# A scan moved ahead of small sums, and its inputs stored and loaded from another queue

### Which function is being tuned?

```
h = modulate(rms_norm(x, norm1_g[i]), sh1, sc1)
u = h.reshape(B, L, 64 groups, 16)
bu_re = einsum("blgh,gph->blgp", u, bbar_re)      # bbar, abr, abi from a, b, log_step
bu_im = einsum("blgh,gph->blgp", u, bbar_im)
xr, xi = associative_scan(complex a * state + bu, axis=1)
y = einsum("ghp,blgp->blgh", c_re, xr) - einsum("ghp,blgp->blgh", c_im, xi)
y = gelu(y + d * h);  val, gate = split(y @ w_out);  mix = val * sigmoid(gate)
```

### What was edited?

VectorE's `back` is cut in two. In the pass with r = 3 the order was products(3), back products(2), back sums(2), scans(3); it is now products(3), back products(2), scans(3), back sums(2). In passes 1 and 2 the order stays. SP's queue stores tiles 0 to 3 of h, which had been 0 and 1, and GpSimd's queue tiles 4 to 7, which had been 2 to 7. `scan_g` of passes 2 and 3 is loaded ahead of the stores of h.

```
         sp.wait_ge(p.done, 2 * KD)
+        g(2)
+        g(3)
         for k in range(KT):
             sp.wait_ge(*NA.after(f"shift{k}"))
             store(sp, k)
         inputs(0)
+        for k in range(KT, 2 * KT):
+            sp.wait_ge(*NA.after(f"shift{k}"))
+            store(sp, k)
         tables(1)
         inputs(1)
-        g(2)
         inputs(2)
         sp.wait_ge(p.summed, p.total_done)
         tables(2)
         inputs(3)
         sp.wait_ge(prep.tz_out, 16 * STEP * PREP_PARTS)
-        g(3)
...
-        for k in range(KT, KD):
+        for k in range(2 * KT, KD):
             pool.wait_ge(*NA.after(f"shift{k}"))
             store(pool, k)
...
-        def back(r):
+        def back_products(r):
...
+        def back_sums(r):
+
             dve.wait_ge(*B.after("m3", r))
...
         for r in range(1, PASSES):
             products(r)
-            back(r - 1)
+            back_products(r - 1)
+            if r + 1 < PASSES:
+                back_sums(r - 1)
             scans(r)
-        back(PASSES - 1)
+        back_sums(PASSES - 2)
+        back_products(PASSES - 1)
+        back_sums(PASSES - 1)
```

### Where does the old version spend its time?

One profiled execution on the slowest core, in us unless ns is written; L12 is line 12 of the kernel. 1 busy time (PEld: TensorE's weight loads), 2 busy tenths in 40 slices (PEclk: granted clock), 3 DMA queues, 4 the chain that ended last, 5 costly groups with the idle time before them and its releaser, 6 DMA issues. The chain is left out here.

```text
span 1380.0 us, 20198 instructions; the slowest of 8 cores (1365.5 to 1380.0 us)
## 1 busy us (share of the span) xinstructions
PE 1255.0 (91%) x8002; PEld 1064.0 (77%) x8002; DVE 766.1 (56%) x1549; ACT 500.7 (36%) x999; POOL 81.6 (6%) x155
## 2 busy tenths in 40 slices
PE   4999998999896889999998989996869999999997
PEld 3877765777785657777776768876759999999997
DVE  3768864336675578787887666645851221252210
ACT  5423334554433234545466732237102211102111
POOL 0000000000000201222222100000000000000000
PEclk9999999999998999999999999998989999999999
DMA  9565640314566112322212786458985888888884
GB/s 281 144 206 154 233 151 19 118 47 153 169 220 209 45 42 72 96 63 83 81 50 68 236 286 187 144 181 222 263 315 187 285 293 282 288 297 277 295 289 150
DMA packets 79033, 247.75 MB, mean 180 GB/s; under 512 B 10198, under 2 KB 22358, under 8 KB 76760
## 3 DMA queue, kind: packets, MB, share of 16 engines
q1 hardware_dynamic: 69084, 216.04, 49.1%
q0 software_dynamic: 9856, 30.42, 6.9%
HBM read 222.83 MB, written 27.79 MB: 182 GB/s over the span
## 5 line engine op out<-in xcount | busy, mean ns | idle before, releaser
L228 PE MATMUL half<-hH,wH 128*128 128x512 f32 x576 | 241.0, 418 | 14.0 <-ACT diff_vT L530 5.5
L228 PE MATMUL half<-hH,wL 128*128 128x512 f32 x576 | 230.1, 399 | 0.0
L228 PE MATMUL half<-hL,wH 128*128 128x512 f32 x576 | 229.6, 399 | 0.0
L2585 PE MATMUL tail_acc<-tail_h,tail_ring 128*128 128x131 f32 (+1 forms) x1792 | 202.0, 274 | 0.0
L2585 PEld LDWEIGHTS tail_acc<-tail_h,tail_ring 128*128 128x128 f32 x1792 | 201.5, 190 | 0.0
L228 PEld LDWEIGHTS half<-hH,wH 128*128 128x128 f32 x576 | 111.6, 194 | 41.2 <-issue 20.2
L228 PEld LDWEIGHTS half<-hH,wL 128*128 128x128 f32 x576 | 111.1, 193 | 24.9
L228 PEld LDWEIGHTS half<-hL,wH 128*128 128x128 f32 x576 | 111.9, 194 | 22.4 <-issue 1.2
L2547 DVE TENSOR_TENSOR tail_scaled<-tail_acc,tail_rstd 128x131 f32<-128x131 f32 (+3 forms) x112 | 33.0, 294 | 125.6 <-PE tail_acc L2585 124.9
L2585 PE MATMUL tail_acc<-tail_g,tail_ring 128*128 128x128 f32 (+1 forms) x832 | 96.4, 275 | 0.0
L2585 PEld LDWEIGHTS tail_acc<-tail_g,tail_ring 128*128 128x128 f32 x832 | 94.7, 191 | 0.0
(11 more groups left out here) (396 smaller groups left out, 2107.0 us busy)
## 6 DMA issues: line engine op xcount, KB each, us to landing
tail_ring<-in_w_ffn_in SPq DMA_DIRECT2D x88, 512.0 KB, 5.1
y_mlstm<-in_w_ada SPq DMA_DIRECT2D x42, 512.0 KB, 6.2
w_stage<-in_w_in SPq DMA_DIRECT2D x36, 512.0 KB, 5.3
tail_ring<-in_w_ffn_out SPq DMA_DIRECT2D x32, 512.0 KB, 4.8
y_mem<-in_w_ada SPq DMA_DIRECT2D x30, 512.0 KB, 5.4
out_w_ada<-in_w_ada SPq DMA_DIRECT2D x24, 512.0 KB, 4.5
tail_ring<-in_conv_w_in SPq DMA_DIRECT2D x24, 512.0 KB, 5.3
tail_ring<-in_ssm_w_out SPq DMA_DIRECT2D x16, 512.0 KB, 11.7
```

The lines of the kernel that those rows point to most:

```text
L228: last = pe.matmul(bank(n, c0, c1), w[:, b, k * P:(k + 1) * P], s["rhs"](x, k)[:, c0:c1], start=(k == 0 and w is self.wH and x == 0), stop ...
L2585: last = pe.matmul(acc[t % NACC][:, s["c0"]:c1], ring[:, n % RING, j * P:(j + 1) * P], s["rhs"][:, k, s["c0"]:c1], start=(k == 0), stop=(k ...
```

### How fast was the old version?

| quantity | value |
|---|---|
| time, median of 3 | 1389.77 us (1378.32 to 1478.78) |
| profiled execution, its time | 1381.73 us |
| profiled execution, span of the slowest core | 1380.0 us |
| spans of the 8 cores | 1365.5 to 1380.0 us |
| TensorE matmul busy | 1255.0 us (91%) |
| VectorE busy | 766.1 us (56%) |
| ScalarE busy | 500.7 us (36%) |
| moved by DMA | 247.75 MB, mean 180 GB/s |

### Faster or slower?

Change in run time: -0.59%.

The changed kernel took 1377.53 us (median of 22 runs), the kernel before 1386.92 us in as many runs. The ratio of the two is 0.9941, with a 95% interval of 0.9919 to 0.9963: about 8.2 us less, between 5.1 and 11.2 us. A few executions of either, up to 1475.66 and 1509.97 us, had a die at a lower clock; the ratio leaves them out. The profiled executions of the two have spans of 1380.0 and 1375.0 us.

The account below looks back on a forecast made before the run. It took the stage as bound by a chain between VectorE and TensorE, at its start by h's way through DRAM. 5.9 + 1 + 2.5 = 9.4 us off the profiled 1381.73 gave about 1372 us, range 1361 to 1385.

Parts of the forecast that it names:

- third term: Read of pass 1 on SP's queue: issued earlier with tiles 2 and 3 off GpSimd's queue, counted as 2.5 us.
- The scans' term: Scans of pass 3 on VectorE: run ahead of the sums, they end before the first half; TensorE's whole 5.94 us wait goes.
- The matmuls behind the wait: TensorE's matmuls after its wait for the last scans, 6.41 us: maybe shorter with less idle time ahead, counted as 1 us.
- the first two terms: At pass 3: 5.9 us from TensorE's wait for the scans, and 1 us from the matmuls behind it.
- The stores' term: Start of pass 1: its read goes out earlier, shortening VectorE's 2.99 us wait for TensorE; counted as 2.5 us.
- the way to the other side: Early matrices and SP's stores delay reads of passes 0 to 2, costing more than the scans give: about 1390 us.

### Why was the prediction right in its sum and wrong in one step?

The prediction was 1372 us from a profiled 1381.73, a gain of 9.4 us made of three terms: 5.9 us for a wait, 1 us for the matmuls behind it, 2.5 us for an earlier read. The measured gain is 8.2 us (5.1 to 11.2). That the sum lies inside this interval is in part luck, since 6.9 us, the sum without its third term, lies there as well; in the profiled executions the stage gave 5.4 us on the mean of the cores, 6.9 us won less 1.5 us lost where the prediction had 2.5 us won.

**The main cause.** Before, VectorE's sums of pass 2 wrote over buffers that TensorE still read in its first output half, so VectorE stood 5.73 us, and the scans of pass 3, which needed nothing from that half, stood behind the sums in VectorE's order. TensorE then waited 5.94 us for those scans. With the scans put ahead of the sums and nothing else changed, the stretch from the products of pass 1 to the tail's first gated product fell from 68.7 to 61.8 us, as in the full change (61.7). With the old order but a third buffer for the sums it fell to 63.7 us: it was that wait, with the scans behind it. What is won there reaches the end of the kernel: the tail behind it took 333.6 to 333.7 us on every core, before and after.

**The scans' term: right in size, not quite in its overlap.** I counted the whole wait of 5.94 us, since the scans would end before the first half does. They don't: TensorE still waited 1.20 us for them on the mean of the cores, so the wait fell by 4.7 us. I had read core 7, where the first half's matmuls pause for 3.91 us; the mean of that pause over the cores was 2.75 us. Where it is short, the first half ends before the scans do. The pause itself was shorter after (1.95 us), and the states of pass 3 began 6.1 us sooner behind the products of pass 1 than before. No run shows that the change shortened the pause: with the stores and loads moved alone it was 2.34 us. After the change VectorE is the bound: from the products of pass 1 to the states of pass 3 the eight cores take 41.2 us each, to within 0.1 us, where they had taken 46 to 50 us.

**The matmuls behind the wait: 1 us counted, 0.6 us measured.** The states of pass 3 took 5.07 instead of 5.71 us on the mean, and what is behind them in the chain 0.2 us less. The chain as a whole gave 6.9 us, as the first two terms had said together, though not in these parts. The windows of TensorE show what the wait did to its clock. They are, from the left, the window, its length, the busy time of each engine with its instructions, the granted clock, the DMA share and GB/s; first before, core 7, then after, core 1:

```profile
1013.00:1018.00 5.00, 1.20 (x43) 0.92 (x34) 0.53 (x3) 0.00 (x0) 0.00 (x0) 0.86 0.97 314
1018.00:1025.00 7.00, 1.04 (x10) 0.46 (x10) 5.62 (x6) 1.09 (x2) 0.00 (x0) 0.50 1.00 408
1025.00:1031.00 6.00, 5.91 (x15) 4.51 (x16) 0.03 (x1) 0.00 (x0) 0.00 (x0) 0.56 0.92 372
```

```profile
1016.00:1021.00 5.00, 1.93 (x59) 1.36 (x48) 5.00 (x7) 0.50 (x2) 0.00 (x0) 1.00 0.98 383
1021.00:1025.00 4.00, 3.91 (x18) 3.26 (x19) 1.11 (x5) 0.59 (x2) 0.00 (x0) 1.00 1.03 417
```

Before, TensorE was busy for 2.2 us of the 12 from 1013 to 1025; its clock fell to 0.50, which is 1.2 GHz, and sixteen matmuls of 272 columns then took 6.41 us. After, the clock stayed at 1.00 (2.4 GHz) through the pause on this core, and the same sixteen took 3.88 us; so they did on three of the eight cores. On the other five they took 5.57 to 6.67 us at a mean clock of 0.57 to 0.69, though the wait ahead of them was only 0.48 to 1.89 us. The Trainium skill, "TensorE: Matmul & The Clock Gate", section "Why this matters for your kernels", advises against idle gaps between bursts of matmuls, since the clock drops in them. The trace before agrees with it; the five cores after show that the last wait alone does not decide.

**The stores' term: wrong.** I predicted 2.5 us from an earlier read of pass 1, because tiles 2 and 3 would no longer go through GpSimd's queue. The stretch from the norm to the products of pass 1 was 44.5 us after and 43.0 before; with the stores and loads moved alone it was 43.5 us, and that kernel took 1.0017 (0.9982 to 1.0053) of the time before. The failed step is the claim that GpSimd's queue was what made the read late. The timeline of GpSimd's queue before, core 7, on which the norm began at 932.67 us, and that of ScalarE, which writes tiles 0 to 3:

```profile
940.61 0.53 POOL L1387 DMA_DIRECT2D s_in<-norm_shifted_a  x1 [14.34 <-ACT norm_shifted_a L1549]
944.95 0.53 POOL L1387 DMA_DIRECT2D s_in<-norm_shifted_a  x1 [3.80 <-ACT norm_shifted_b L1549]
```

```profile
933.99 8.41 ACT L1549 ACTIVATE norm_shifted_a<-norm_scaled,mods 128x1024 f32<-128x1024 f32 x4 [1.35 <-DVE norm_scaled L1638]
```

GpSimd's queue had issued the store of tile 2 at 7.9 us after the norm, as soon as the tile was there, and that of tile 3 at 12.3 us, 2.6 us after the tile. The larger part came behind: the read that needs tile 3 was issued another 10.0 us later on the mean of the cores. On SP's queue the two stores stand behind the reads of pass 0, which themselves wait for the stores of tiles 0 and 1. In the full change they went out 13.4 and 14.2 us after the norm (means of the cores), and the read followed 12.5 us behind the second, at 26.6 us instead of 22.3. With the matrices back in their old place the second store went out at 12.6 us, and the read followed 11.7 us behind it. So the other queue issued tile 3 no sooner, and the tile landed no faster. The waits of SP's queue (total us, times, longest) show the same, before on core 7 and then after on core 1:

```profile
SPq L1402 <- DMA s_in<-norm_shifted_a: 13.1, 2, 10.8
```

```profile
SPq L1402 <- DMA s_in<-norm_shifted_a: 15.3, 2, 11.7
```

The longest of each is the wait of the reads of pass 1 for tiles 2 and 3 to land. These travel beside the reads of pass 0 and the stores of the other tiles: the share of the DMA engines was 1.14 from 945 to 957 us on core 7 before, and 1.03 from 950 to 964 us on core 1 after. The stores of tiles 0 and 1, which went out ahead of all that, landed in 2.6 us on core 7 before. That the full DMA engines are what makes the later stores slow is likely, and was not tried. The early matrices added to it. They went out at 928.18 us on core 1, and the read of pass 0 was issued 9.5 us after the norm on the mean instead of 8.4; with them back in their old place it was 8.3 us. TensorE then began pass 0 at 19.2 us instead of 21.8, though with the stores and loads moved alone, matrices early, it began at 20.1 us. The Trainium skill, "DMA: Bandwidth & Descriptors", section "Queues, rings and completion order", says that each DMA engine takes the descriptors of one queue in their order; that fits stores which land late behind 2 MB of matrices on the same queue, though no run here separates the order from the bandwidth that the matrices take. I also misread a row: the 2.35 us of "two stores" are the distance between two issues, each of which waited for its tile, not the cost of issuing.

This is the way to the other side that the prediction named, the read of pass 0 held up, but at some 1 us of it and not at more than the scans gave. How much the stores and loads cost stays uncertain: the starts of single cores spread from 41.5 to 47.5 us after, so that the difference of 1.5 us between the means is no more than likely, and the whole times of the variants don't tell it apart from nothing.

### What carries over to other kernels?

When an engine waits for a buffer, look at what stands behind that instruction in the engine's order and doesn't need the buffer; moving it ahead needed no memory here, and a third buffer gave 5.0 us where the new order gave 6.9. A store moved to another queue goes out when that queue's earlier work lets it: compare when the old queue had issued it with what stands ahead of it on the new one, and look how much of the delay lies between issue and landing, which the other queue did not shorten here. A term taken from one core's pause should be taken from all cores first.

### What did the runs show of the hardware?

After the change the low clock of TensorE was moved rather than spared. On core 1 after, TensorE kept 1.00 through the states of pass 3 and then fell in the tail's first matmuls, after 7.5 busy us of the 11 ahead of them:

```profile
1025.00:1036.00 11.00, 7.47 (x209) 6.77 (x207) 2.16 (x9) 2.90 (x9) 0.00 (x0) 0.99 0.34 134
1036.00:1040.00 4.00, 4.00 (x22) 4.00 (x23) 0.00 (x0) 1.65 (x3) 0.00 (x0) 0.59 0.01 4
1040.00:1044.00 4.00, 4.00 (x38) 4.00 (x38) 0.65 (x2) 0.77 (x3) 0.00 (x0) 1.00 0.71 201
```

The first 64 matmuls of the tail took 9.02 us there, and 9.05 us on the two other cores whose states of pass 3 had taken 3.88 us. On the five cores where the states had taken 5.57 us or more, core 3 among them, they took 7.40 us. From the products of pass 1 to the tail's first gated product cores 1 and 3 took the same, 61.5 and 61.6 us: a stretch at the low clock fell somewhere in each. It need not: with the matrices loaded late, core 1 ran both at 1.00 (3.88 and 7.40 us), and its chain took 59.9 us. A gain read from the matmuls right behind a wait (2.53 us between 6.41 and 3.88) is therefore too large; it has to be read at the end of the stage.

TensorE also paused inside the first half, at the same instruction (ahead of the last ten matmuls of `from_states`) on every core and in every kernel, for 0.5 to 3.9 us, waiting for no engine that the profile shows. The DMA queue that loads instructions points to a cause. From the DMA view of core 1 after, for 1017 to 1018 us, where the pause lies from 1017.32 to 1019.85 us (packets, MB, share):

```profile
q8 instruction: 1, 0.02, 5.8%
```

On all 32 cores of four kernels (before, after, the stores and loads alone, and the matrices loaded late) one such packet falls 2.0 to 3.3 us ahead of the pause's end, and no second one in the 5 us ahead of that end. So TensorE most likely waited there for its next instructions, though the view does not say for which engine a packet is. The DMA engines were full in that stretch (share 0.97 and 0.98 in the windows above); whether that sets the length of the pause was not tried. It matters here, since the pause decides whether the first half or the scans end last.
